# A two-block decoder kernel: the decaying-state mixer's gates are prepared beside its in-projection, and four smaller moves

**Profile.** One profiled execution on the slowest core, in us unless ns is written; L12 is line 12 of the kernel. 1 busy time (PEld: TensorE's weight loads), 2 busy tenths in 40 slices (PEclk: granted clock), 3 DMA queues, 4 the chain that ended last, 5 costly groups with the idle time before them and its releaser, 6 DMA issues.

```text
span 3317.0 us, 43032 instructions
## 1 busy us (share of the span) xinstructions
PE 2998.5 (90%) x18450; PEld 2469.7 (74%) x18450; DVE 1639.4 (49%) x2640; ACT 1006.3 (30%) x1604; POOL 84.6 (3%) x131
## 2 busy tenths in 40 slices
PE   7997689998889899999987899999999999886898
PEld 7983578777679778887634578887888878773898
DVE  5786272467576643324254343324333243774554
ACT  3422231222244432223324332223222223223443
POOL 0012100000000000000000000000000000000000
PEclk9998889899999999999978999999999999887899
DMA  5559634432535422223100122222222324000354
GB/s 208 173 175 320 189 117 143 150 127 102 204 131 178 145 82 97 86 91 125 61 26 1 39 89 90 85 96 98 89 102 79 112 93 141 11 29 1 116 171 133
DMA packets 63646, 373.66 MB, mean 113 GB/s; under 512 B 11336, under 2 KB 12840, under 8 KB 28576
## 3 DMA queue, kind: packets, MB, share of 16 engines
q1 hardware_dynamic: 53744, 350.77, 30.8%
q0 software_dynamic: 7376, 19.62, 2.2%
q10 hardware_dynamic: 2336, 0.52, 0.1%
HBM read 365.16 MB, written 3.29 MB: 111 GB/s over the span
## 4 chain that ended last, share of the span: by engine, by line
PE 81%; DVE 11%; DMA 3%; ACT 3%; issue 1%; POOL 0%; DVEq 0%; ACTq 0%; POOLq 0%
PE psum L282 18%; PE psum L284 18%; PE psum L283 18%; PE psum L1367 3%; PE psum L2331 2%; PE psum L2827 2%; DMA ring<-in_ada_s 2%; PE psum L2820 1%; PE psum L720 1%; PE psum L299 1%; PE psum L2354 1%; DVE w_lo L269 1%; PE psum L300 1%; PE psum L301 1%; DVE st L2386 1%
## 5 line engine op out<-in xcount | busy, mean ns | idle before, releaser
L269 DVE TENSOR_TENSOR w_lo<-ring,w_hi 128x1024 fp32r<-128x1024 f32 (+3 forms) x527 | 572.2, 1093 | 717.4 <-ACT w_hi L261 716.1
L282 PE MATMUL psum<-x_hi,w_hi 128*128 128x512 f32 (+1 forms) x2448 | 833.3, 340 | 22.8 <-DVE w_lo L269 17.0
L283 PE MATMUL psum<-x_lo,w_hi 128*128 128x512 f32 (+1 forms) x2448 | 826.3, 338 | 0.0
L284 PE MATMUL psum<-x_hi,w_lo 128*128 128x512 f32 (+1 forms) x2448 | 826.0, 337 | 0.0
L261 ACT CAST w_hi<-ring 128x1024 fp32r<-128x1024 f32 (+3 forms) x527 | 490.3, 942 | 852.8 <-PE psum L284 764.5
L282 PEld LDWEIGHTS psum<-x_hi,w_hi 128*128 128x128 f32 x2448 | 465.3, 190 | 81.7 <-DVE w_lo L269 19.9
L284 PEld LDWEIGHTS psum<-x_hi,w_lo 128*128 128x128 f32 x2448 | 465.7, 190 | 49.8
L283 PEld LDWEIGHTS psum<-x_lo,w_hi 128*128 128x128 f32 x2448 | 465.7, 190 | 49.2
L282 PE MATMUL psum<-u_hi,w_hi 128*128 128x512 f32 (+1 forms) x704 | 258.8, 368 | 3.1 <-DVE w_lo L269 3.0
L284 PE MATMUL psum<-u_hi,w_lo 128*128 128x512 f32 (+1 forms) x704 | 255.2, 363 | 0.0
L283 PE MATMUL psum<-u_lo,w_hi 128*128 128x512 f32 (+1 forms) x704 | 255.2, 363 | 0.0
(11 more groups left out here) (553 smaller groups left out, 3957.2 us busy)
## 6 DMA issues: line engine op xcount, KB each, us to landing
ring<-in_ada_r SPq DMA_DIRECT2D x40, 1024.0 KB, 5.0
ring<-in_conv_in SPq DMA_DIRECT2D x32, 1024.0 KB, 4.9
ring<-in_ada_s SPq DMA_DIRECT2D x32, 1024.0 KB, 10.6
ring<-in_f00a SPq DMA_DIRECT2D x22, 1024.0 KB, 4.9
ring<-in_f01a SPq DMA_DIRECT2D x22, 1024.0 KB, 4.9
ring<-in_f10a SPq DMA_DIRECT2D x22, 1024.0 KB, 4.9
ring<-in_f11a SPq DMA_DIRECT2D x22, 1024.0 KB, 4.9
ring<-in_ple SPq DMA_DIRECT2D x32, 640.0 KB, 3.9
```

Source lines behind the costliest of these rows:

```text
L269: dve.tensor_tensor(fr(lo[:, 0:w]), self.ring[:, c % NS, at:at + w], hi[:, 0:w], SUB).then_inc(*self.lo_done.up())
L282: pe.matmul(out, wh, xh, start=start and k == 0, stop=False)
L283: pe.matmul(out, wh, xl, start=False, stop=False)
L284: mm = pe.matmul(out, wl, xh, start=False, stop=stop and end)
```

**Starting point.**

| | us |
| --- | --- |
| median of 3 runs | 3313.55 (3309.6 to 3318.57) |
| profiled execution | 3318.32, span 3317.0 |
| PE busy | 2998.5 (90%) |
| PEld busy | 2469.7 (74%) |
| DVE busy | 1639.4 (49%) |
| ACT busy | 1006.3 (30%) |
| chain that ended last | PE 81%, DVE 11%, DMA 3%, ACT 3%, issue 1% |

**Task.**

```python
def first_block(x, ...):       # layers: conv, ssm, rwkv, conv
    ...
def second_block(x, c, ctx, ...):
    for l in range(2):
        mod_x = jnp.split(jax.nn.silu(c) @ ada_w[l] + ada_b[l], N_MOD, axis=-1)
        mod_c = jnp.split(jax.nn.silu(c_ctx)[None, :] @ ada_w[l] + ada_b[l], N_MOD, axis=-1)
        ...                    # half_ffn; mixer_ab (l = 0) or mixer_cd (l = 1); half_ffn

def mixer_cd(hx, hc, w_in, lb, ...):
    px, pc = split(hx @ w_in), split(hc @ w_in)
    def hgrn_inputs(p, direction):
        z, lbd = p[1 + direction], lb[direction]
        logf = jnp.logaddexp(jnp.log(lbd), jnp.log1p(-lbd) + jax.nn.log_sigmoid(z))
        key_in = -jnp.expm1(logf)
        return silu(p[0]), key_in, p[3], logf        # flipped in time for direction 1
    ...                        # hgrn_chunk_scan, forward and backward, context then latent
    y_x = jnp.concatenate([hgrn_out(o_lat, px),
                           neighbourhood_attention(dq, dk, dv, dk_c, dv_c, d_rpb)], -1) @ w_out
```

**Patch.** The start loads x first, on SyncE's queue ahead of the ring, and the constants by GpSimd, and only x is waited for at once. One of the nine portions of the modulation (8 chunks) goes from the state-space layer to round 2 of the RWKV layer. In both mixers' out-projection the values are rounded tile by tile (8 pieces) and not in two halves. In the decaying-state mixer the sigmoids, bound, clamp and logarithm of both ways are issued between the tiles of the in-projection, into buffers of their own or over the raw gates; the masks are loaded during it too. The backward way's first exponentials, its first scores and the clearing of `SS` are issued ahead of the forward way's state steps. The load of the bias waits for the last use of the backward gates (`ends`, 6), since it lies over them, and VectorE adds it after the two norms and not before them.

```diff
-ADA_SSM = 4
+ADA_SSM = 3
...
-    s = m.signals(dma="got")
+    s = m.start = m.signals(dma="got x")
+    nc.sync.dma_start(m.H[:, :, 0:T], t["x"]).then_inc(*s.x.up())
     for dst, name in ((m.cols, "cols"), (m.ident, "ident"), (m.ones, "ones"), (m.blk64, "blk64")):
         pool.dma_start(dst, t[name][:, :]).then_inc(*s.got.up())
-    pool.dma_start(m.H[:, :, 0:T], t["x"]).then_inc(*s.got.up())
-    for eng in (nc.tensor, nc.vector, nc.scalar, pool):
-        eng.wait_ge(*s.got.all())
+    nc.scalar.wait_ge(*s.x.at(1))
+    nc.vector.wait_ge(*s.x.at(1))
...
+        if l == 0:
+            pe.wait_ge(*m.start.got.at(4))
...
@@ ssm_layer, in tensor() @@
-        ada_tensor(m, ada, 1)
         for i in range(3):
             turn_b(i + 1)
             ada_tensor(m, ada, 2)
@@ -954,16 +956,16 @@
             turned_in(i)
             ada_tensor(m, ada, 2)
             inputs(i + 1)
-            ada_tensor(m, ada, 2)
+            ada_tensor(m, ada, 1)
             inputs_turned(i + 1)
             turned_back(i)
-            ada_tensor(m, ada, 2)
+            ada_tensor(m, ada, 1)
             local(i + 1)
             ada_tensor(m, ada, 1)
             outputs(i)
         outputs_turned(2)
         turned_in(3)
-        ada_tensor(m, ada, 2)
+        ada_tensor(m, ada, 1)
         turned_back(3)
...
-            ada_scalar(m, ada, 1)
+            if i:
+                ada_scalar(m, ada, 1)
...
@@ rwkv_layer, twice in each of the levels 0 to 3 of round i @@
-                    ada_tensor(m, ada, 1 if more else 2)
+                    ada_tensor(m, ada, 1 if i < 2 else 2)
...
@@ mixer_out @@
-        m.multiply_pair(bank[0:2], p0, KT, x_at, lambda k: s.ready.at(k // 4 + 1))
+        m.multiply_pair(bank[0:2], p0, KT, x_at, lambda k: s.ready.at(k + 1))
...
-        m.round_x(s.rounded, x_hi, att, KT)
+        for k in range(KT):
+            act.copy(fr(x_hi[:, k, :]), att[:, k, :]).then_inc(*s.rounded.up())
...
-        m.rest_x(s.ready, s.rounded, x_hi, x_lo, att, KT)
+        for k in range(KT):
+            rest_tile(m, s.ready, s.rounded, x_hi, x_lo, att, k)
...
@@ mixer_cd @@
+    b.KY, b.PS, b.masks = r(4, N, name="ky"), r(4, N, name="ps"), r(15, P, name="masks")
+    lbt, lb, ol = r(8), r(8), r(8)
+    b.lbt = lbt
     p0, v0 = m.first_part["cd_in"], m.first_part["cd_v"]
     places = [(b.ZF[:, k, :], N) for k in range(4)] + [(b.ZB[:, k, :], N) for k in range(4)] + \
         [(b.DK[:, k, :], N) for k in range(4)] + [(b.Q[:, k, :], T) for k in range(4)] + \
         [(b.GT[:, k, :], T) for k in range(4)] + [(b.DQ[:, k, :], T) for k in range(4)]
     gates = range(12, 20)
     norm.into(x_hi, x_lo)
-    s = m.signals(act="gate value", dve="tile", dma="got")
+    s = m.signals(act="gate value lb_done sig logf", dve="tile lbt_done ky clamped", dma="got")
+    V = m.V
+    ways = (b.PS, b.KY, b.ZF), (b.ZB, b.ZF, b.ZB)
+    def sigmoids(dr):
+        forget, let_in, z = ways[dr]
+        act.wait_ge(*s.tile.at(4 * dr + 4))
+        if dr:
+            act.wait_ge(*s.sig.at(2))
+        act.activation(flat(let_in), flat(z), ACT.Sigmoid, scale=-1.0).then_inc(*s.sig.up())
+        if dr:
+            act.wait_ge(*s.sig.at(3))
+        act.activation(flat(forget), flat(z), ACT.Sigmoid).then_inc(*s.sig.up())
+    def logs(dr):
+        act.wait_ge(*s.clamped.at(dr + 1))
+        act.activation(flat(ways[dr][0]), flat(ways[dr][0]), ACT.Ln).then_inc(*s.logf.up())
+    def bounded(dr):
+        forget = ways[dr][0]
+        dve.wait_ge(*s.lb_done.at(2))
+        dve.wait_ge(*s.sig.at(2 * dr + 2))
+        for k in range(4):
+            c = 4 * dr + k
+            op = dve.tensor_scalar(forget[:, k, :], forget[:, k, :], ol[:, c:c + 1], lb[:, c:c + 1], MUL, ADD)
+        op.then_inc(*V.did())
+    def inward(dr):
+        let_in = ways[dr][1]
+        for k in range(4):
+            op = dve.tensor_scalar(let_in[:, k, :], let_in[:, k, :], ol[:, 4 * dr + k:4 * dr + k + 1], None, MUL)
+        op.then_inc(*s.ky.up())
+    def clamp(dr):
+        forget = ways[dr][0]
+        dve.wait_ge(*V.done())
+        dve.tensor_scalar(flat(forget), flat(forget), 1.1e-19, None, MAX).then_inc(*s.clamped.up())
 
...
+        pool.dma_start(flat(b.masks), m.t["h_masks"][:, 0:15 * P]).then_inc(*s.got.up())
...
+            if i == 3:
+                act.wait_ge(*s.lbt_done.at(1))
+                act.activation(lb, lbt, ACT.Sigmoid).then_inc(*s.lb_done.up())
+                act.activation(ol, lbt, ACT.Sigmoid, scale=-1.0).then_inc(*s.lb_done.up())
+            if i in (5, 9):
+                sigmoids(i // 8)
+            if i in (21, 22):
+                logs(i - 21)
...
+            if i in (8, 12):
+                bounded(i // 12)
+            if i in (9, 13):
+                inward(i // 12)
+            if i in (10, 14):
+                clamp(i // 12)
...
@@ attention_cd @@
+    ways = (b.PS, b.KY), (b.ZB, b.ZF)
...
-        pool.wait_ge(*m.w_used.all())
-        pool.dma_start(flat(masks), m.t["h_masks"][:, 0:15 * P]).then_inc(*s.got.up())
-        pool.wait_ge(*s.sig.at(4))
+        pool.wait_ge(*s.ends.at(6))
...
+        scores(0, -1)
...
+            if dr == 0:
+                scores(1, -1)
...
+        def exps(dr, lv):
+            PS, (tg, so) = ways[dr][0], ((1, 0), (0, 1))[dr]
+            h, W = 1 << lv, (M, Mq)[lv % 2]
+            act.wait_ge(*s.updated.at(8 * dr + lv + 1))
+            if lv:
+                act.wait_ge(*s.scored.at(2 * (8 * dr + lv)))
+            else:
+                act.wait_ge(*before.logf.at(dr + 1))
+            if dr and lv == 0:
+                act.wait_ge(*s.qh.at(1))
+            if dr and lv == 1:
+                act.wait_ge(*s.state_out.at(2))
+            act.activation(halved(W, h, tg), halved(PS[:, :, 0:T], h, tg), ACT.Exp).then_inc(*s.exps.up())
+            act.activation(halved(W, h, so), halved(SS[:, :, 0:T], h, so), ACT.Exp).then_inc(*s.exps.up())
+
         act.wait_ge(*before.tile.at(16))
-        act.wait_ge(*s.lbt_done.at(1))
-        act.activation(lb, lbt, ACT.Sigmoid).then_inc(*s.lb_done.up())
-        act.activation(ol, lbt, ACT.Sigmoid, scale=-1.0).then_inc(*s.lb_done.up())
-        for dr, Z in enumerate((b.ZF, b.ZB)):
-            if dr:
-                act.wait_ge(*s.state_out.at(2))
-            tg, so = (1, 0) if dr == 0 else (0, 1)
-            act.activation(flat(PS), flat(Z), ACT.Sigmoid).then_inc(*s.sig.up())
-            act.activation(flat(KY), flat(Z), ACT.Sigmoid, scale=-1.0).then_inc(*s.sig.up())
-            act.wait_ge(*s.clamped.at(dr + 1))
-            act.activation(flat(PS), flat(PS), ACT.Ln).then_inc(*s.logf.up())
-            act.wait_ge(*s.logf.at(dr + 1))
-            for lv in range(7):
-                h, W = 1 << lv, (M, Mq)[lv % 2]
-                if lv:
-                    act.wait_ge(*s.updated.at(8 * dr + lv + 1))
-                    act.wait_ge(*s.scored.at(2 * (8 * dr + lv)))
-                else:
-                    act.wait_ge(*s.updated.at(8 * dr + 1))
-                act.activation(halved(W, h, tg), halved(PS[:, :, 0:T], h, tg), ACT.Exp).then_inc(*s.exps.up())
-                act.activation(halved(W, h, so), halved(SS[:, :, 0:T], h, so), ACT.Exp).then_inc(*s.exps.up())
+        exps(0, 0)
+        for dr in range(2):
+            for lv in range(1, 7):
+                exps(dr, lv)
             act.wait_ge(*s.updated.at(8 * dr + 8))
             act.activation(flat(SS), flat(SS), ACT.Exp).then_inc(*s.kv_exp.up())
             act.wait_ge(*s.added.at(8 * dr + 8))
-            act.activation(M, PS[:, :, 0:T], ACT.Exp).then_inc(*s.q_exp.up())
+            act.activation(M, ways[dr][0][:, :, 0:T], ACT.Exp).then_inc(*s.q_exp.up())
             for n in range(3):
                 act.wait_ge(*s.turned.at(3 * dr + n + 1))
                 act.copy(flat(khT[:, n, :, :]), bank[n][:, :]).then_inc(*s.kht.up())
+            if dr == 0:
+                exps(1, 0)
...
+        dve.memset(flat(SS), 0.0).then_inc(*s.updated.up())
...
-            dve.wait_ge(*s.sig.at(2 * dr + 1))
-            for k in range(4):
-                c = 4 * dr + k
-                op = dve.tensor_scalar(PS[:, k, :], PS[:, k, :], ol[:, c:c + 1], lb[:, c:c + 1], MUL, ADD)
-            op.then_inc(*V.did())
-            dve.wait_ge(*s.sig.at(2 * dr + 2))
-            for k in range(4):
-                op = dve.tensor_scalar(KY[:, k, :], KY[:, k, :], ol[:, 4 * dr + k:4 * dr + k + 1], None, MUL)
-            op.then_inc(*s.ky.up())
-            step()
-            dve.tensor_scalar(flat(PS), flat(PS), 1.1e-19, None, MAX).then_inc(*s.clamped.up())
-            dve.memset(flat(SS), 0.0).then_inc(*s.updated.up())
-            dve.wait_ge(*s.logf.at(dr + 1))
+            dve.wait_ge(*before.logf.at(dr + 1))
...
+            if dr == 0:
+                dve.wait_ge(*s.turned.at(3))
+                dve.memset(flat(SS), 0.0).then_inc(*s.updated.up())
...
+        norm_q.vector()
+        norm_k.vector()
         dve.wait_ge(*s.biased.at(2))
```

(88 more changed lines are left out.)

**After the run.** The edit saved 1.2% of the run time.

The kernel takes 3271.84 us (3267.4 to 3290.65, four runs) where the kernel before, run beside it, takes 3316.06 us: a ratio of 0.9881 with a 95% interval of 0.9858 to 0.9904, 44 us less. The four runs lie 23 us apart, so a part that is worth some 10 us is judged by the stretches of the traces and not by the medians alone.

The account below looks back on a forecast made before the run. TensorE was taken to bound the kernel as a whole, with each part of the change acting where it stands idle. The terms -10.5 - 11.5 - 20 + 5 - 6 - 3 + 4 gave -42 us, so 3272 us, range 3258 to 3290.

Parts of the forecast that it names:

- Gates of the decaying-state mixer: decaying-state mixer, between in-projection and first scores: the gate chain goes, about 10.5 us forward and 11.5 us backward.
- State-space layer: state-space layer: eight fewer modulation chunks to wait for save some 20 us; the RWKV layer gives 5 us back.
- Start: before the first matmul: x, loaded first, and one chunk are there by 11 us, so 6 us go.
- Out-projections: both mixers: rounding the values by tile starts the two out-projections earlier, together 3 us.
- Bias after the norms: decaying-state mixer: the bias pass over 4096 columns takes 3.6 us or more, so 4 us are lost.
- The bad case: whole kernel, 3322 us: state-space layer gains only 5, RWKV exposes new chunks (+20), bias and in-projection stalls eat mixer's 22.

**Why the prediction was right, and where a term was off.**

The time forecast was 3272 us in a range of 3258 to 3290, as a sum of -42 us; the kernel takes 3271.84 us, 44 less than before. The main cause of the gain is that the gates of the decaying-state mixer left the chain: with the mixer of before put back alone the kernel took 3292.69 us, 20.9 more, and the stretch behind its projection was 18.0 us longer. The direction, the causes and the largest term were right; the term of the out-projections was less than half of what it measured, the two of the modulation's portion were each off, and 4 us of the difference between the two profiles belong to no part of the change.

1. **Gates of the decaying-state mixer (forecast 22 us, the main cause; 18 us net of the bias forecast, 18.0 measured).** The chain between the in-projection and the first scores was table load, sigmoid, bound, clamp, clearing and logarithm, with TensorE idle, and once more between the two ways. With the mixer of before put back alone that stretch took 394.2 us where it is 376.2 after. Forward the gain was 9.3 us and not 10.5, since the path behind the eviction was not the one forecast. The forecast left one table load of 1.28 us and the first exponential on it. The exponential does start later than that, 3.4 us after the values are evicted, as it waits for the clearing of `SS`; but it is off the path. TensorE itself is the path: 3.75 us of matmuls that clear the output banks, 6.44 us of scores and 4.41 us of products with them, where later batches of the latter two take 3.43 and 3.34. The granted clock was 0.50 in the first two and 0.73 in the third, and 1.00 behind them. Backward it was 12.5 us and not 11.5; where that 1 us comes from stays open. The moved work was to cost little, and the projection takes 191.7 us where it took 190.9.

2. **State-space layer (forecast 20 us gained, 5 lost to the RWKV layer; 16.2 and 6.8 measured over all traces).** The reading was right that the ring's transfers set the pace: in the kernel before, halving only the modulation's transfers there made the layer's stretch 27.1 us shorter (370.8 to 343.7; the kernel took 3284.23 us in one run), while doing only a small part of the matmuls on them took nothing (stretch 370.6, one run of 3315.55 beside 3316.94 us). The DMA engines were busy for the whole of the window at 322 GB/s. The two sizes were each off. The forecast counted some 28 chunks in 83.7 us, 3 us each, and cut the 24 us of eight chunks to 20 by guess. In the trace TensorE works on 24 chunks in that time, 3.5 us each, and taking eight out gave 2.0 us each: the waits for chunks fell by 15.7 us and 34.5 stayed. And eight chunks at 1.06 us of TensorE were to hide partly in the RWKV layer's gaps, while 6.8 us of some 8.5 show. With the portion moved back alone the kernel took 3282.58 us, 10.7 more, beside the 9.4 of the two stretches.

3. **Start (forecast 6 us).** The first matmul starts at 15.57 us and not at 21.39, 5.8 us earlier, and the state-space layer's first load is 5.3 to 7.2 us earlier in the five traces that have the change. One piece was not seen: ScalarE's table load of 1.28 us was hidden behind x's arrival and is now paid. No run has the start of before in the kernel after; the gain is read from the traces.

4. **Out-projections (forecast 3 us together, 7.2 measured): this term was mis-sized.** The forecast took only an earlier start, and too little of it: TensorE starts 2.9 and 1.4 us earlier, 4.3 together. Rounded in two halves again, the kernel took 3281.6 us, 9.8 more, and the two stretches 3.4 and 3.8 us more. Of the first, 2.9 us are the earlier start (1.47 us after rounding begins and not 4.35) and 0.6 the first matmuls themselves; of the second, 1.4 and 1.3 us, the rest comes later. The first matmuls are faster where fewer of them run at half clock: in the decaying-state mixer the granted clock from the rounding to the next weights is 0.82 with two halves and 1.00 by tile. Filling the gap with idle matmuls kept the clock at 1.00 too, though it didn't shorten the whole stretch, so how much the clock alone gives stays open.

5. **Bias after the norms (forecast 4 us lost, 4.3 measured).** The last norm ends 50.4 us earlier than before, the attention starts 46.1 us earlier, and between the two stands VectorE's addition of 4.35 us. That the later load would be hidden was right: it had landed some 27 us before it was used. The cost is read from the chain; no run moves the addition alone.

The sum, -42, came as near to the timed 44 as it did by luck, because the errors of its terms nearly cancel: 5.6 us too much for the modulation's portion, 4.2 too little for the out-projections. The measured terms (18.0 with the bias in it, less 0.8, 9.4, 5.8 and 7.2) add up to 39.6 us; the runs show the rest of the 44 for none of them. The bad case was put at 3322 us, while its own terms (5 gained and 20 lost on the modulation, 6 and 3 gained, nothing from the mixer) give 3320. The profiles differ by 49.3 us, of which 4.0 are the first mixer's attention. That code is the same in all kernels and took 183.5 or 183.6 us in five traces and 179.5 or 179.6 in three.

**What to carry to other kernels.**

Where one engine's chain of small steps stands between two stretches bound by TensorE, move what needs only early results into the stretch ahead: the gates' 18 us cost 0.8 us there. For work that streams weights as a filler, look at the DMA share of that very stretch before counting matmuls: at a share of 1.00 each of eight chunks cost 2.0 us there, though TensorE needs 1.06 us for one, and 0.9 us in the stretch that took them over. After such a move ask what becomes the next path (here a table load of 1.28 us, 3.75 us of clearing matmuls and the first scores at half clock, the bias of 4.35 us), since each takes back a little.

**What the runs showed of the hardware that was not expected.**

- TensorE's granted clock at the start of the decaying-state mixer's out-projection went with how the wait ahead of it was filled. After 2.9 us without a matmul, 47 matmuls took 8.3 us at a granted clock of 0.68 in the kernel before, and 7.0 at 0.82 with two halves put back into the kernel after. After 1.4 us without one they took 5.7 at 1.00, and with idle matmuls in the longer wait the clock was 1.00 too. The wait is the same in the first two, so its length alone doesn't fix the time.
- The same attention code, in eight profiled executions, took one of two lengths and nothing between, 183.5 or 179.5 us, and the clock differs with them. In the 40 us that begin 115 us behind the first load of `f01a` the granted clock was 0.80 in all five long ones and 0.89 in all three short ones, and in the 24 us behind that 0.92 or 0.93 against 1.00; ahead of that the two agree within 0.01. No part of the change decides which comes up; each kernel was profiled once, so whether it goes by the execution or by the build stays open.
- A switch of ScalarE's table to the exponential's was 1.28 us in the trace after, and the exponential started 0.02 us after it. The section on what a table load costs, in the Trainium skill's page "ScalarE: Activation LUTs", gives 1283 ns for the load, which agrees, and 1380 ns of drain beside it for every switch; the chain shows no such piece here, and the measurement decides. What ScalarE waited for ahead of this load was the clearing of `SS` by VectorE, and in the trace before, the load ahead of the first sigmoids starts 0.07 us behind the copy before it.
